# A decoder block on eight cores: order of the front loads, and four pieces of VectorE work given to GpSimd

### What does this kernel compute?

```python
D_MODEL, BATCH, SEQ, SSM_GROUPS, SSM_GROUP, SSM_STATE = 1024, 8, 2048, 32, 16, 64

def _complex_combine(e1, e2):
    a1r, a1i, b1r, b1i = e1
    a2r, a2i, b2r, b2i = e2
    return (a2r * a1r - a2i * a1i,
            a2r * a1i + a2i * a1r,
            a2r * b1r - a2i * b1i + b2r,
            a2r * b1i + a2i * b1r + b2i)

def _s5_branch(u, A_re, A_im, log_dt, B_re, B_im, C_re, C_im, D_skip, w_glu, b_glu):
    bsz, L, _ = u.shape
    uf = u.astype(jnp.float32).reshape(bsz, L, SSM_GROUPS, SSM_GROUP)
    ar = A_re.astype(jnp.float32)
    ai = A_im.astype(jnp.float32)
    dt = jnp.exp(log_dt.astype(jnp.float32))[:, None]
    mag = jnp.exp(ar * dt)
    abar_r = mag * jnp.cos(ai * dt)
    abar_i = mag * jnp.sin(ai * dt)
    den = ar * ar + ai * ai
    nr = abar_r - 1.0
    coef_r = (nr * ar + abar_i * ai) / den
    coef_i = (abar_i * ar - nr * ai) / den
    bu_r = jnp.einsum('gnp,blgp->blgn', B_re.astype(jnp.float32), uf)
    bu_i = jnp.einsum('gnp,blgp->blgn', B_im.astype(jnp.float32), uf)
    b_r = coef_r * bu_r - coef_i * bu_i
    b_i = coef_r * bu_i + coef_i * bu_r
    a_r = jnp.broadcast_to(abar_r, (1, L, SSM_GROUPS, SSM_STATE))
    a_i = jnp.broadcast_to(abar_i, (1, L, SSM_GROUPS, SSM_STATE))
    _, _, s_r, s_i = lax.associative_scan(_complex_combine, (a_r, a_i, b_r, b_i), axis=1)
    y = (jnp.einsum('gpn,blgn->blgp', C_re.astype(jnp.float32), s_r)
         - jnp.einsum('gpn,blgn->blgp', C_im.astype(jnp.float32), s_i)
         + D_skip.astype(jnp.float32).reshape(SSM_GROUPS, SSM_GROUP) * uf)
    y = jax.nn.gelu(y.reshape(bsz, L, SSM_WIDTH))
    y = y * jax.nn.sigmoid(y @ w_glu.astype(jnp.float32) + b_glu.astype(jnp.float32))
    return y.astype(u.dtype)

def _dsa_branch(q, k, v, qi, ki, wi):   # per block of 128 queries
    ...
        rel = jax.nn.relu(jnp.einsum('bqhd,bsd->bqhs', qib.astype(jnp.float32), kif))
        iscore = jnp.einsum('bqhs,bqh->bqs', rel, wib.astype(jnp.float32) * w_scale)
        iscore = jnp.where(visible[None], iscore, -jnp.inf)
        _, idx = lax.top_k(iscore, k_sel)      # k_sel = 256
    ...                                        # softmax attention over those keys

def reference(...):
    for l in range(DEPTH):
        h = _rms(x, norm1_g[l])
        proj = h @ w_in[l]
        u, q, k, v, qi, ki, wi, gates = jnp.split(proj, IN_SPLITS, axis=-1)
        y_ssm = _s5_branch(u, A_re[l], A_im[l], log_dt[l], B_re[l], B_im[l], C_re[l], C_im[l],
                           D_skip[l], w_glu[l], b_glu[l])
        q = _rms(q.reshape(bsz, L, N_HEADS, HEAD_DIM), q_norm_g[l])
        k = _rms(k, k_norm_g[l])
        ki = _rms(ki, idx_k_norm_g[l])
        qi = qi.reshape(bsz, L, IDX_HEADS, IDX_DIM)
        y_att = _dsa_branch(q, k, v, qi, ki, wi)
        g_ssm, g_att = jnp.split(gates, N_BRANCH, axis=-1)
        merged = (jax.nn.sigmoid(g_ssm) * (y_ssm @ w_proj_ssm[l])
                  + jax.nn.sigmoid(g_att) * (y_att @ w_proj_attn[l]))
        x = x + merged @ w_out[l]
        h2 = _rms(x, norm2_g[l])
        x = x + (jax.nn.silu(h2 @ w_ffn_gate[l]) * (h2 @ w_ffn_up[l])) @ w_ffn_down[l]
    return x
```

### What was edited?

In the front, the loads of the small eigenvalue parameters go ahead of the first x tile, and the loads of Wq and Wkv are issued after x tiles 0 and 2. GpSimd multiplies each x tile by the norm weight in place (float32), and VectorE only scales the result by 1/rms into bf16. GpSimd builds the imaginary C tables in eight pieces; VectorE keeps the real C tables and both B tables. The first casts of weights are tied to x tiles 12 and 15 and then to the k/v products of tiles 4, 6, ..., where they were tied to x tiles 4 to 14. The angle table leaves the front: GpSimd makes it at the start of the main part in six operations, and ScalarE's sine follows there. In the main part GpSimd does the additions and subtractions ahead of and behind each scan; VectorE keeps products and scans. The later casts get a spacing of 6 us in the planner, and all durations in the planner that belong to the moved work are new, so the order of each engine's list changes too. The parts that the text speaks of:

```diff
...
@@ -179,7 +179,9 @@
     for tt in range(16):
         add("SP", "x", ("x", tt), 2.6, [], prio=0, ring="X", freer=("xn", tt))
         add("ACT", "st", ("st", tt), 1.45, [("x", tt)], prio=1)
-        add("DVE", "xn", ("xn", tt), 1.6, [("st", tt)], prio=1, ring="XB", freer=("tx", tt))
+        add("DVE", "rn", ("rn", tt), 0.15, [("st", tt)], prio=0)
+        add("POOL", "xg", ("xg", tt), 2.6, [("st", tt)], prio=0)
+        add("DVE", "xn", ("xn", tt), 0.65, [("xg", tt), ("rn", tt)], prio=0, ring="XB", freer=("tx", tt))
         add("PE", "tx", ("tx", tt), 1.0, [("xn", tt)], prio=1, ring="T", freer=("xe", tt))
         tc = tt // 4
         af = [("tx", tt)]
...
@@ -221,25 +223,28 @@
     for ct in range(4):
...
+        add("PE", "pair", ("m1", n), 1.3 if n % 2 else 0.02, [("ch", 24 + n // 2), ("pt", n // 2 * 2 + 1), ("us", 3, 3)], prio=2.3, ring="U", freer=("mf", n))
         add("ACT", "mf", ("mf", n), 0.62, [("m1", n // 2 * 2 + 1)], prio=2.2)
     add("POOL", "z", ("z", 0), 4.0, [("us", 3, 3)], prio=1)
     for i8 in range(8):
         add("SP", "m0", ("m0", i8), 0.3, [("kf", 7), ("z", 0)], prio=1)
-    for i in range(4):
-        af = [("m1", 7), ("wt", 7), ("kk", 7), ("km", 15)] if i == 0 else []
-        add("DVE", "cs", ("cc", i), [2.1, 2.1, 4.1, 4.0][i], af, prio=1)
-    add("ACT", "tab", ("rot", 0), 5.0, [("cc", 3)], prio=1)
+    add("POOL", "wl", ("wl", 0), 0.8, [("xg", 0)], prio=0.5)
+    add("POOL", "wl", ("wl", 1), 0.8, [("xg", 2)], prio=0.5)
+    add("POOL", "rho", ("rho", 0), 2.2, [("exk", 0)], prio=3)
+    for i in range(8):
+        add("POOL", "pt", ("pt", i), 4.4, [("ch", 9)], prio=2)
+    for i in range(N_CONV_A):
+        add("POOL", "cv", ("cv", i), 0.8, [("xn", [12, 15][i])] if i < 2 else [("km", 2 * i)], prio=1)
     return P.run()
 
 
...
@@ -312,12 +317,16 @@
         b = qt // 4
         add("ACT", "ya", ("ya", qt), 0.62, [("ot", qt)] + ([("m2", b - 2, 7)] if b >= 2 else []), prio=1)
 
+    for i in range(6):
+        add("POOL", "cc", ("cc", i), [4.8, 2.5, 2.5, 4.8, 2.5, 4.8][i], [], prio=0.3)
+    add("ACT", "rot", ("rot", 0), 5.5, [("cc", 5)], prio=0.3)
     for n in range(8):
         add("PE", "stm", ("stm", n), 1.9, [], prio=0.6, ring="PR", freer=("r1", n))
-        add("DVE", "s5", ("r1", n), 1.45, [("stm", n)], prio=0.6, ring="PP", freer=("bk", n))
-        add("DVE", "s5", ("r2", n), 0.8, [], prio=0.6)
-        add("DVE", "s5", ("scn", n), 1.25, [], prio=0.6)
-        add("DVE", "s5", ("bk", n), 2.0, [], prio=0.6)
+        add("DVE", "s5", ("r1", n), 1.45, [("stm", n), ("rot", 0)], prio=0.6, ring="PP", freer=("bk", n))
+        add("POOL", "s5p", ("r2", n), 1.5, [("r1", n)], prio=0.5)
+        add("DVE", "s5b", ("scn", n), 1.25, [("r2", n)], prio=0.6)
+        add("DVE", "s5b", ("bq", n), 1.35, [], prio=0.6)
+        add("POOL", "s5q", ("bk", n), 1.5, [("bq", n)], prio=0.5)
     for n in range(16):
         add("PE", "ym", ("ym", n), 1.8, [("bk", n // 2)] + ([("ys", n // 4 - 2, 3)] if n >= 8 else []), prio=0.6, ring="PR", freer=("gx", n))
         add("ACT", "gq", ("gq", n), 0.62, [("ym", n), ("bk", 7)], prio=0.6, ring="GG", freer=("gx", n))
...
+        add("POOL", "cv", ("cv", i), 0.85, [("cv", i - 1)] if i > N_CONV_A else [], prio=1, apart=6.0 if i > N_CONV_A else 0.0)
 
     loads = weight_loads()
     slot_last = {}
...
         IOP = S2.take([128, 33], F32)
-        IOKI = S2.take([128, 128], I32)
         IOPI = S2.take([128, 33], I32)
         QT = [S2.take([128, 4, 128], BF16) for _ in range(2)]
         rsq = S2.take([128, NT, 10], F32)
...
@@ -974,9 +991,6 @@
                     e.activation(out=RHO1, in_=XD, func=AF.Exp, scale=16.0).then_inc(ac.sem, ac.up("exk"))
                 elif kind == "sin":
                     e.activation(out=PK, in_=PH, func=AF.Sin, scale=TWO_PI_DOWN).then_inc(ac.sem, ac.up("sin"))
-                else:
-                    e.wait_ge(ch.sem, ch.at("rot"))
-                    e.activation(out=CS, in_=CS, func=AF.Sin, scale=TWO_PI_DOWN).then_inc(ac.sem, ac.up("rot"))
 
         def chain(e):
             def settle(inst, key=None):
...
             for q in range(4):
-                tables(e, q, ("b", q, 0), BBr, BBi, BtR, ALU.subtract, RVr, RVi, 16)
+                tables(e, slice(4 * q, 4 * q + 4), ("b", q, 0), pr_r, Ta, Tb, BBr, BBi, BtR, ALU.subtract, RVr, RVi, 16)
                 yield
-                tables(e, q, ("b", q, 1), BBi, BBr, BtI, ALU.add, RVr, RVi, 16)
+                tables(e, slice(4 * q, 4 * q + 4), ("b", q, 1), pr_r, Ta, Tb, BBi, BBr, BtI, ALU.add, RVr, RVi, 16)
                 yield
             e.wait_ge(c_in.sem, 32)
             for q in range(4):
-                tables(e, q, ("c", q, 0), CTr, CTi, CAr, ALU.subtract, PK[:, 1], PK[:, 0], 17)
+                tables(e, slice(4 * q, 4 * q + 4), ("c", q, 0), pr_r, Ta, Tb, CTr, CTi, CAr, ALU.subtract, PK[:, 1], PK[:, 0], 17)
                 yield
-                tables(e, q, ("c", q, 1), CTr, CTi, CAi, ALU.subtract, PWN, PK[:, 1], 17)
-                yield
-
-        def tables(e, q, key, V0, V1, out, op, P0, P1, k1):
-            sl = slice(4 * q, 4 * q + 4)
+
+        def tables(e, sl, key, done, ta, tb, V0, V1, out, op, P0, P1, k1):
+            ns = sl.stop - sl.start
             for a0, a1 in ((0, 16), (16, k1)):
                 n = a1 - a0
                 if n <= 0:
                     continue
 
...
+                e.tensor_tensor(out=ta[:, :, 0:n, :], in0=pw(P0), in1=vv(V0), op=ALU.mult).then_inc(done.sem, done.up())
+                e.tensor_tensor(out=tb[:, :, 0:n, :], in0=pw(P1), in1=vv(V1), op=ALU.mult).then_inc(done.sem, done.up())
+                e.wait_ge(done.sem, done.n)
+                e.tensor_tensor(out=out[:, sl, a0:a1, :], in0=ta[:, :, 0:n, :], in1=tb[:, :, 0:n, :], op=op).then_inc(done.sem, done.up(key))
+                e.wait_ge(done.sem, done.n)
 
         def dve(e):
             e.wait_ge(io_done.sem, io_done.at("iota"))
@@ -1092,16 +1104,17 @@
             steps = chain(e)
             for st in P.seq["DVE"]:
                 kind = st[0]
-                if kind == "xn":
+                if kind == "rn":
                     tt = st[1]
-                    if tt == 0:
-                        e.wait_ge(g1_in.sem, 16)
                     e.wait_ge(sqs.sem, sqs.at(tt))
                     e.reciprocal(out=rs1[:, tt:tt + 1], in_=rt1[:, tt:tt + 1]).then_inc(rcp.sem, rcp.up(tt))
+                elif kind == "xn":
+                    tt = st[1]
+                    e.wait_ge(xg.sem, xg.at(tt))
                     if tt >= 3:
                         e.wait_ge(tr.sem, tr.at(tt - 3))
                     e.wait_ge(rcp.sem, rcp.at(tt))
-                    e.scalar_tensor_tensor(out=xnb[tt % 3], in0=xbuf[tt % 3], scalar=rs1[:, tt:tt + 1], in1=g1b, op0=ALU.mult, op1=ALU.mult).then_inc(xn.sem, xn.up(tt))
+                    e.tensor_scalar(out=xnb[tt % 3], in0=xbuf[tt % 3], scalar1=rs1[:, tt:tt + 1], scalar2=None, op0=ALU.mult).then_inc(xn.sem, xn.up(tt))
                 elif kind == "ch":
                     next(steps)
                 elif kind == "red":
@@ -1157,59 +1170,55 @@
                     kr = KR[:, :, g0:g0 + 8].rearrange("p t (q g2) -> p g2 q t", g2=2)[:, n % 2]
                     e.tensor_copy(out=kr[:, :, 16:128], in_=kv[:, :, 16:128])
                     e.tensor_tensor(out=kr[:, :, 0:16], in0=kv[:, :, 0:16], in1=DI[:, g0:g0 + 8, :].rearrange("p (q g2) t -> p g2 q t", g2=2)[:, n % 2], op=ALU.add).then_inc(k_ev.sem, k_ev.up(n))
-                else:
-                    n = st[1]
-                    if n == 0:
-                        e.wait_ge(m1_mm.sem, m1_mm.at(7))
-                        e.wait_ge(w_tr.sem, w_tr.at(7))
-                        e.wait_ge(k_mm.sem, k_mm.at(7))
-                        i = e.tensor_tensor(out=CS[:, 0], in0=TK.unsqueeze(2).to_broadcast([128, 16, 128]), in1=IOK.unsqueeze(1).to_broadcast([128, 16, 128]), op=ALU.mult)
-                    elif n == 1:
-                        i = e.tensor_scalar(out=CS[:, 1], in0=CS[:, 0], scalar1=0.25, scalar2=None, op0=ALU.add)
-                    elif n == 2:
-                        e.wait_ge(kv_mm.sem, kv_mm.at(15))
-                        for b in range(4):
-                            e.wait_ge(sxn[b].sem, 16)
-                        i = e.tensor_scalar(out=KTMP, in0=CS, scalar1=MAGIC, scalar2=MAGIC, op0=ALU.add, op1=ALU.subtract)
-                    else:
-                        i = e.tensor_tensor(out=CS, in0=CS, in1=KTMP, op=ALU.subtract)
-                    i.then_inc(ch.sem, ch.up("rot" if n == 3 else None))
-                    e.wait_ge(ch.sem, ch.n)
 
         def pool(e):
             e.iota(iota_i, pattern=[[1, 128]], base=0, channel_multiplier=-1).then_inc(io_done.sem, io_done.up("iota"))
...
-            e.iota(IOKI, pattern=[[1, 128]], base=0, channel_multiplier=0).then_inc(io_done.sem, io_done.up())
...
-            e.tensor_copy(out=IOP, in_=IOPI).then_inc(io_done.sem, io_done.up())
```

(137 more changed lines are left out.)

20 lines of the change are left out of this document (7 added, 13 removed).

### Where does the old version spend its time?

How to read it: one execution, slowest core, us unless ns; L and a number is a source line. 1 busy time by engine, 2 the same in 40 slices (tenths; PEclk the granted TensorE clock), 3 DMA queues, 4 the chain that set the end, 5 groups by cost and what they waited for, 6 DMA issues and landing times.

```text
span 1530.3 us, 24340 instructions; the slowest of 8 cores (1499.0 to 1530.3 us)
## 1 busy us (share of the span) xinstructions
PE 1177.9 (77%) x6902; PEld 534.5 (35%) x6902; DVE 994.7 (65%) x1572; ACT 816.3 (53%) x1248; POOL 274.3 (18%) x1056
## 2 busy tenths in 40 slices
PE   0645774436848869979977998875987899997999
PEld 0322442213413324423323443322433344443444
DVE  2746878597696778877888788878777721133211
ACT  2543353436635677667658865886788444023110
POOL 1000010453132312322311222223111000000000
PEclk9876897555767969989988998986998899998999
DMA  8797032999994403423622232331221223492321
GB/s 175 157 155 144 13 80 38 105 131 107 127 183 165 171 32 116 141 84 118 209 99 87 87 140 104 108 138 45 97 100 60 110 84 110 139 352 100 138 97 55
DMA packets 48579, 179.77 MB, mean 117 GB/s; under 512 B 5760, under 2 KB 18320, under 8 KB 37872
## 3 DMA queue, kind: packets, MB, share of 16 engines
q1 hardware_dynamic: 39712, 148.98, 29.3%
q0 software_dynamic: 8736, 29.24, 15.8%
HBM read 189.02 MB, written 43.52 MB: 152 GB/s over the span
## 4 chain that ended last, share of the span: by engine, by line
PE 41%; issue 12%; DVE 11%; ACT 10%; POOL 4%; DMA 2%; DVEq 0%; ACTq 0%; POOLq 0%; SPq 0%
PE psall L1522 15%; PE psall L1536 7%; PE psall L1491 6%; PE psall L1406 4%; ACT arena L1570 4%; DVE arena L1787 3%; PE psall L1502 3%; ACT arena L1587 2%; PE psall L1403 2%; PE psall L1418 2%; DVE arena L1771 1%; DMA arena<-qi_scratch 1%; ACT arena L1558 1%; DVE arena L1804 1%; POOL arena L1909 1%
## 5 line engine op out<-in xcount | busy, mean ns | idle before, releaser
L1570 ACT ACTIVATE arena<-arena 128x768 uint8<-128x768 f32 (+6 forms) x224 | 303.8, 1356 | 132.4 <-POOL arena L1910 125.0
L1787 DVE TENSOR_SCALAR_CACHE_REDUCE arena<-arena 128x640 uint8<-128x640 f32 (+6 forms) x224 | 314.5, 1408 | 78.3 <-POOL arena L1910 74.8
L1522 PE MATMUL psall<-arena 128*128 128x512 bf16 x1408 | 319.9, 383 | 3.9 <-ACT arena L1644 2.7
L1522 PEld LDWEIGHTS psall<-arena 128*128 128x128 bf16 x1408 | 136.9, 99 | 171.8 <-issue 15.0
L1587 ACT ACTIVATE arena<-psall 128x1024 bf16<-128x1024 f32 x136 | 138.5, 1019 | 102.8 <-PE psall L1406 102.5
L1491 PE MATMUL psall<-arena 128*128 128x512 bf16 x768 | 182.3, 396 | 8.3 <-DVE arena L1826 6.6
L1536 PE MATMUL psall<-arena 128*128 128x512 bf16 x704 | 162.6, 384 | 4.2 <-DMA arena<-wd_scratch 3.2
L1908 POOL TENSOR_SCALAR arena<-arena 128x2 int32<-128x2 f32 x210 | 53.4, 254 | 507.8 <-DVE arena L1787 351.9
L1865 DVE TENSOR_TENSOR arena<-arena,psall 128x512 bf16<-128x512 f32 x88 | 59.9, 685 | 89.1 <-PE psall L1522 75.7
L1491 PEld LDWEIGHTS psall<-arena 128*128 128x128 bf16 x768 | 76.5, 101 | 107.5 <-issue 27.6
L1418 PE MATMUL psall<-arena 128*128 128x65 bf16 x1088 | 61.8, 205 | 58.6 <-ACT arena L1587 58.3
(11 more groups left out here) (242 smaller groups left out, 1668.1 us busy)
## 6 DMA issues: line engine op xcount, KB each, us to landing
arena<-wgu_scratch SPq DMA_DIRECT2D x44, 1024.0 KB, 4.9
arena<-wm_scratch SPq DMA_DIRECT2D x32, 768.0 KB, 6.5
arena<-x SPq DMA_DIRECT2D x32, 512.0 KB, 6.8
...
```

The source lines that it names most:

```text
L1522: i = e.matmul(bank(st), lhsT=w[:, kc, :], rhs=XB[:, kc, :], start=(kc == 0), stop=(kc == 7))
L1570: e.activation(out=jk[:, 0:width(qt)], in_=isc[qt], func=AF.Sign, bias=bias, accum_out=CNT[:, k, 1:2]).then_inc(ca.sem, ca.up((k, j)))
L1787: e.tensor_scalar(out=jk[:, 0:width(qt)], in0=isc[qt], scalar1=thr, scalar2=float(KSEL - width(PAIR[k][1])), op0=ALU.is_ge, op1=ALU.add, a ...
```

### How long did it take before?

| | us |
|---|---|
| time, median of 3 (lowest, highest) | 1522.77 (1521.52, 1523.15) |
| the profiled execution's own time | 1531.85 |
| its span, slowest core (all cores) | 1530.3 (1499.0 to 1530.3) |
| VectorE busy / TensorE busy / ScalarE busy / GpSimd busy | 994.7 / 1177.9 / 816.3 / 274.3 |
| last conv of x tiles issued by the front | 124.5 |
| main part's first GpSimd instruction | 271.35 |

### What happened to the run time?

Run time went up by 2.5%.

| | before | changed |
|---|---|---|
| time, median (lowest to highest), us | 1522.96 (1521.52 to 1525.44) | 1559.89 (1557.23 to 1565.76) |
| ratio to the kernel before, 95% interval | | 1.0247 [1.0222, 1.0273] |
| span of the profiled core, us | 1530.3 | 1558.9 |
| GpSimd / VectorE busy, us | 274.3 / 994.7 | 432.4 / 1017.2 |
| square of the last x tile starts | 131.4 | 132.7 |

The change is 2.5% slower. In the two profiled executions the main part starts 16 us sooner and ends 29 us later, so it is 45 us longer. The profiled execution of the kernel before (1531.85 us) lies 9 us above its median, so the traces show 29 us of the 37 us that the medians differ by. In some executions the cores of one die show a lower granted clock and the time is some per cent longer; the medians and ratios here leave those out.

The account below looks back on a forecast made before the run. The front was taken as bound by DMA until 140 us, then by VectorE; its overlapping gains were put at 45 us and the main part at zero: 1522.8 - 45 = 1478 us, 8 times in 10 between 1450 and 1508.

Parts of the forecast that it names:

- x tiles 45 us sooner: Front: casts of weights move later, into the stretch where DMA is idle, so x tiles come some 45 us sooner.
- VectorE relieved by some 33 us in the front: Front: VectorE loses half the C tables, near 15 us plus waits, the angles, about 10, and perhaps 8 of normalized tiles.
- GpSimd's product of 2 to 3 us a tile: Front: GpSimd's new product of 1024 elements per x tile takes an estimated 2 to 3 us and fits between loads.
- The wait for the indexer's queries: Main part: spread casts take away most of the 15.25 us wait for these queries, about 10 us.
- The main part counted as zero: Main part: angles and sine, some 25 us partly hidden by bisection, offset by shorter wait and VectorE's relief of about 13.
- The way to the other side: GpSimd limits the front, engines slow each other, scans and bisection wait: 45 us given back, 1530 us; slower 0.07.

### Why was the prediction wrong?

**Main cause.** The forecast was a gain of 45 us (1478 us); measured was 1559.89 us against 1522.96, ratio 1.0247 [1.0222, 1.0273]. The loss comes from the two pieces of work that GpSimd took over in the main part, the angle table and the sums around the scans. With both put back on VectorE, and all else kept, the ratio fell to 1.0043 [1.0016, 1.0071]. The traces show two ways from there to the end.

First, each of the 32 steps of the first bisection passes GpSimd, whose list is in order, and they stood behind operations of up to 7.3 us: from first to last count that bisection took 126.3 us where it had taken 82.9, and 89.7 with both pieces back. The table lengthened its first four steps by 18 us and the sums the next twelve by 24. It ended 28 us later than before, and the last of the seven bisections 38 us later (1229.5 against 1191.3 us).

Second, the table holds up the scans and with them the state-space branch, whose gate operations on VectorE, during which the second bisection nearly stands still, began at 433.7 us where they had begun at 416.5. With the sums alone put back the first bisection ended only 5.5 us later than in the kernel before, but the gate operations began 21 us later, the second bisection ended 21 us later, and the ratio was still 1.0200. How the loss divides between the two ways in the changed kernel no run shows.

One piece alone gave less: 1.0155 [1.0126, 1.0184] with the angle table back, 1.0200 [1.0177, 1.0223] with the sums back; the two single gains add to 0.0139 of the 0.0204 that both gave, so the two pieces seem to make each other worse, though the intervals leave that unsure.

**x tiles 45 us sooner: this step failed first.** It held DMA to be what spaced the x tiles, since ScalarE waited 48.3 us for them. For the kernel before that reading stands: with the casts moved a load of x landed after 6.1 us (median) in place of 19.8, and the wait fell to 15.5 us. But the last tile's square still began at 132.7 us where it had begun at 131.4. What failed is the step from a faster load to a sooner tile. Three x buffers are refilled as VectorE frees them, and the change had put a GpSimd product and pieces of the tables ahead of the scaling that frees them: the loads' wait for VectorE rose from 53.8 to 73.8 us, and the last tile was scaled at 147.0 us, 14 us after its square began and 14 us later than before. The next limit stood right behind the one that was removed.

**VectorE relieved by some 33 us in the front: mis-sized.** Half of the C tables and the angles did leave it. The normalized tiles, counted as a saving of 8 us, cost 6 us more: 16 scalings of 1670 ns, 26.5 us in all, where scaling and product together had taken 20.5 us. Between 40 and 160 us VectorE was busy 105.4 us, against 73.9 before; tables were now built there, with products of 1.7 us each that had taken 1.2. Behind 160 us VectorE was free (24.2 of 60 us), and TensorE was busy 51.5 of the 60 us. TensorE was overlooked there: in the kernel before it was busy for all 20 us from 140 to 160 us. In sum the main part started 16 us sooner, mostly since the angle table had moved into it: three kernels with the changed front but the table back in it started their main part at 265.9, 271.2 and 273.5 us, where the kernel before started it at 271.3. A gain of the front apart from the angles does not show.

**GpSimd's product of 2 to 3 us a tile: right** at 2.58 us, but "fits between loads" was not: it shared GpSimd with table pieces and slowed VectorE. With that product put back on VectorE in a kernel that kept only the front's parts, the last tile was scaled at 124.9 us in place of 147.8, and VectorE's table products took 1386 ns in place of 1669. The ratio was 1.0007 [0.9975, 1.0038], against 1.0038 [1.0018, 1.0057], so a gain in time is not shown.

**The wait for the indexer's queries: right.** It was to lose about 10 us of 15.25 and is 2.48 us. It bought nothing: VectorE's sums of the scores ran beside the angle table, so ScalarE's first count came 26.6 us after the main part's start, where it had come 16.6 us after, and the steps behind it stood in GpSimd's list.

**The main part counted as zero: this was the costly error.** The angles were to take some 25 us, partly hidden by the bisection, and VectorE's relief and the shorter wait were to pay for them. The main part became 45 us longer instead, a part of which is the table that had left the front. The first rotation came 48.8 us after the main part's start; the six operations on 128x2048 elements took 3.6 to 7.3 us each, 32.4 us in all, and the 1.9 us copy of the same size was no measure for them. And the bisection hid nothing, since it needs the same engine. The start of the scans was taken for what was at stake, and the bisection for what would hide it. The start of the dense part is no measure of the end either: with the casts' spacing taken out it came 18 us sooner and the kernel was slower still (1.0314 [1.0272, 1.0355]). What tracked the time in the other runs was the last bisection: its last count stood at 1191 us in the kernel before, at 1185, 1191 and 1193 us in the three kernels without GpSimd's new main-part work (ratios 1.0007, 1.0038 and 1.0043), and at 1204, 1216 and 1230 us in those at 1.0155, 1.0200 and 1.0247. The kernel without the spacing is the exception, at 1221 us: 344 us of work followed its last count, 329 us that of the changed kernel, and 336 to 339 us all others.

**The way to the other side** was named: bisection steps behind GpSimd's long operations, the scans delayed, both engines slower. Its price, 45 us and a little more off the gain, was set at 1530 us; since the front's gain was hardly there, the same mechanism ended at 1560.

**How the two engines meet.** In the changed kernel an operation of VectorE on 128x512 float32 took 4.81 us while GpSimd worked on its table, and the next one, with GpSimd idle, 0.75 us. The Trainium skill, SBUF — State Buffer, section "SBUF: two separate sides", says that VectorE and GpSimd share a port pair, and that of a VectorE operation with two inputs in SBUF and a GpSimd operation the one that starts first keeps the other out for its whole instruction. The trace agrees that VectorE's operations with two inputs in SBUF stall beside GpSimd. It does not bear out the whole-instruction part: two such operations of 0.62 us ran at 265.8 and 266.5 us inside a GpSimd operation recorded from 261.6 to 267.0 us.

Most of the first bisection's delay is queueing and not slower steps. In the twelve steps that became 24 us longer, the steps' own operations took 18.9 us of GpSimd against 15.1, while 25.0 us of sums stood in the same list.

What stays open: why the list of the kernel without spacing left more dense work behind the last bisection, how the loss divides between the first bisection and the late state-space branch, and what the 0.4% is that the front's parts cost.
